# The Strassen form for the down projection of the first block's last FFN, and the memory's squares one round later

### What does this kernel compute?

```
x = x + 0.5 * swiglu(rmsnorm(x, ffn2_norm[i]), ffn2_w_gate[i], ffn2_w_up[i], ffn2_w_down[i])
swiglu(h, w_gate, w_up, w_down) = (silu(h @ w_gate) * (h @ w_up)) @ w_down      # 1024 -> 2816 -> 1024
```

### What was edited?

The last FFN of block 1 takes the Strassen form. `pe_ffn_tok` goes; the three `_ffn_sw` functions get an index q, 0 for this FFN and 1, 2 for the old users, and their semaphore counts are renumbered. Down blocks and half slots of its weights are laid out as in the second block, but the first gate and up slots stay by features. For q = 0:

- ScalarE copies a half slot's 512 columns out of PSUM (`copy_out`); DVE multiplies all of it by the token factor (`scale`); ScalarE takes the silu of the gate half in place (`silu_normed`); DVE multiplies the halves. Two buffers alternate (`silu_sw`, `silu_odd`).
- The order on DVE is factor, weight sums, product, side sum, two low parts, factor, third low part, then `second_half`, p, q, sums.
- The first round's hidden features go straight into `side0`, with the weight sums between the gate product and the rest, and TensorE's second half slot waits for them.
- The join adds half of the sum to x, and `dve_entry` waits for it.

In the first FFN three rounds are written out instead of two, and GpSimd's squares of the memory wait for the second round's h_lo.

```diff
-PEEL = 2
+PEEL = 3
-        SQUARE_STEPS = 7
+        SQUARE_STEPS, MEM_ROUND = 7, 2
...
         def pool_mem_squares(pool):
             def ready(k):
                 if k == 0:
                     pool.wait_ge(mem_loaded, 16)
+                    pool.wait_ge(ffn_hl, MEM_ROUND)
...
-        def pe_ffn_sw(pe, l, c, m_in, m_out):
+        def pe_ffn_sw(pe, q, c, m_in, m_out):
             def half(s, i3, n):
                 pe.wait_ge(lo_ready, c + s + 1 + 3 * i3)
                 if isinstance(n, int) and n == HALVES - 1:
+                    pe.wait_ge(sw_joined, JOINED * q + 2)
                 elif not isinstance(n, int) or n > 1:
+                    if q == 0:
+                        pe.wait_ge(ffn_hh, HALF0 + n)
...
             half(2, 0, 0)
+            if q == 0:
+                pe.wait_ge(fin_log, 4)
                 for t in range(2):
+                    for k in range(DT):
+                        last = pe.transpose(ps[:, 2 * t + k // 4, (k % 4) * P:(k % 4 + 1) * P], x[:, k, t * P:(t + 1) * P], ident)
+                last.then_inc(x_turned, 1)
+                pe.wait_ge(ffn_mul, HALF0 + 1)
...
             half(3, 0, 1)
+            if q == 0:
+                pe.wait_ge(x_tok_set, 1)
             down_a(0, 4, 0, True)
             down_b(0, True)
...
+            def copy_out(n, slots, v):
+                act.wait_ge(slot_used, c3 + slots)
+                act.wait_ge(ffn_mul, HALF0 + 1 if isinstance(n, int) and n < 2 else HALF0 + n)
+                act.activation(v, half_ps(n), ACT.Copy).then_inc(ffn_hh, 1)
+            def silu_normed(n, v):
+                act.wait_ge(ffn_gate, HALF0 + n + 2)
+                act.activation(v[:, 0:T], v[:, 0:T], ACT.Silu).then_inc(ffn_silu, 1)
...
             with act.Fori(1, SW - 1) as i:
+                if q == 0:
+                    copy_out(2 * i, 3 * i + 3, silu_sw)
+                    act_hi(act, c + 5, r3 + i)
+                    silu_normed(2 * i, silu_sw)
+                    three_hi(6, i)
+                    copy_out(2 * i + 1, 3 * i + 5, silu_odd)
+                    act_hi(act, c + 7, r3 + i)
+                    silu_normed(2 * i + 1, silu_odd)
...
                 p_high(i + 1, 4 + 3 * i)
                 q_high(i + 1)
                 sums_high(i + 1)
...
+            def scale(n, v):
+                dve.wait_ge(ffn_hh, HALF0 + (COPIED0.get(n, n + 1) if isinstance(n, int) else n + 1))
+                dve.tensor_tensor(pair(v), pair(v), bcast(stat[:, :], 2), ALU.mult).then_inc(ffn_gate, 1)
...
+            if q == 0:
+                dve.wait_ge(fin_factor, 4)
+                dve.wait_ge(slot_used, c3 + 2)
+                dve.tensor_tensor(pair(hidden_sw), pair(gate0_ps), bcast(stat[:, :], 2), ALU.mult).then_inc(ffn_gate, 1)
+                weight_sums(0, 4, 0)
+                dve.wait_ge(ffn_silu, HALF0 + 1)
+                dve.tensor_tensor(pair(silu_sw), pair(silu_sw), bcast(stat[:, :], 2), ALU.mult).then_inc(ffn_scaled, 1)
+                dve.wait_ge(ffn_scaled, HALF0 + 1)
+                for m in range(2):
+                    w = slice(m * T, (m + 1) * T)
+                    last = dve.tensor_tensor(side_m(side0, m), thirds(silu_sw[:, w]), thirds(ps[:, 6, w]), ALU.mult)
+                last.then_inc(ffn_mul, 1)
...
             with dve.Fori(1, SW - 1) as i:
+                if q == 0:
+                    scale(2 * i, silu_sw)
+                    weight_sums(i + 1, 6, i)
                 mul(2 * i, side_m(side, 0))
...
                 side_first(i + 1)
-                weight_sums(i + 1, 6, i)
+                if q:
+                    weight_sums(i + 1, 6, i)
                 dve_lo(dve, c + 5, r3 + i)
                 three_lo(6, i)
-                second_half(i + 1)
-                dve_lo(dve, c + 7, r3 + i)
+                if q == 0:
+                    scale(2 * i + 1, silu_odd)
+                    dve_lo(dve, c + 7, r3 + i)
+                    second_half(i + 1)
+                else:
+                    second_half(i + 1)
+                    dve_lo(dve, c + 7, r3 + i)
                 p_low(i + 1)
                 q_low(i + 1)
                 sums_low(i + 1)
...
-                    pe_ffn_tok(pe, 2 * n + 1, f2, None, 0)
+                    pe_ffn_sw(pe, 0, f2, None, 0)
```

More of the change, by code:

```diff
@@ L623, in pe_down_part @@
             return last
[L625 to L694, removed]
@@ L702, in build @@
         SW = FPAIRS - 2
-        HALVES, HALF0 = 2 * LASTF, 4 * FPAIRS
+        HALVES, HALF0 = 2 * LASTF, 3 * FPAIRS
         sums = view(0, 4, 512)
@@ L749, in down_b @@
             def down_b(i, first=False):
[L750 to L753, removed]
+                pe.wait_ge(sw_q_lo, SW * q + i + 1)
+                pe.wait_ge(sw_sums_lo, SW * q + i + 1)
+                if first and q == 0:
+                    pe.wait_ge(ffn_hh, HALF0 + 2)
+                elif first:
+                    pe.wait_ge(ffn_silu, HALF0 + (HALVES + 1) * q + 3)
                 for n, (bank, w) in enumerate(((2, 3), (BANK_M6, 2), (BANK_M5, 0), (BANK_M7, 1))):
@@ L944, in dve_ffn_sw @@
[L944 to L955 removed]
+            if q == 0:
+                dve.wait_ge(fin_factor, 4)
[5 more added lines that the diff above has]
+                dve.wait_ge(ffn_scaled, HALF0 + 1)
+                for m in range(2):
+                    w = slice(m * T, (m + 1) * T)
+                    last = dve.tensor_tensor(side_m(side0, m), thirds(silu_sw[:, w]), thirds(ps[:, 6, w]), ALU.mult)
+                last.then_inc(ffn_mul, 1)
+                three_lo(4, 0)
+                sums_low(0)
+                dve.wait_ge(ffn_mul, HALF0 + 1)
+                side_first(0, side0)
+                side_rest(0, side0)
+                p_low(0, side0)
+                scale(0, silu_sw)
+                q_low(0, side0)
+                mul(0, side_m(side, 0))
+                dve.wait_ge(ffn_mul, HALF0 + 2)
+                side_first(1)
+                dve_lo(dve, c + 5, r3)
+                scale(1, silu_odd)
+                weight_sums(1, 6, 0)
+                three_lo(6, 0)
+                second_half(1)
+                p_low(1)
+                dve_lo(dve, c + 7, r3)
+                q_low(1)
+                sums_low(1)
+            else:
+                weight_sums(0, 4, 0)
+                dve.wait_ge(slot_used, c3 + 2)
+                dve.wait_ge(ffn_silu, HALF0 + (HALVES + 1) * q + 1)
+                dve.tensor_tensor(pair(hidden_sw), pair(silu_sw), ps[:, 6:8, 256:512], ALU.mult).then_inc(ffn_mul, 1)
+                three_lo(4, 0)
+                sums_low(0)
+                mul(0, side_m(side, 0))
+                dve.wait_ge(ffn_hh, HIDDEN_HI[q])
+                side_first(0, side0)
+                side_rest(0, side0)
+                p_low(0, side0)
+                q_low(0, side0)
+                dve.wait_ge(ffn_mul, HALF0 + (HALVES + 1) * q + 2)
+                side_first(1)
+                dve_lo(dve, c + 5, r3)
+                second_half(1)
+                weight_sums(1, 6, 0)
+                three_lo(6, 0)
+                p_low(1)
+                dve_lo(dve, c + 7, r3)
+                q_low(1)
+                sums_low(1)
@@ L3202, in _pad, with _ffn @@
     return out
-def _ffn(gate, up, down, by_tokens=False):
+def _ffn(gate, up, down, by_tokens=False, by_features_first=False):
     g, u, d = _pairs(gate), _pairs(up), _accs(down)
```

287 lines of the change are left out of this document (171 added, 116 removed).

### What does the profiler show before the change?

How to read it: one execution, slowest core, us unless ns; L and a number is a source line. 1 busy time by engine, 2 the same in 40 slices (tenths; PEclk the granted TensorE clock), 3 DMA queues, 4 the chain that set the end, 5 groups by cost and what they waited for, 6 DMA issues and landing times.

```text
span 1980.8 us, 35134 instructions
## 1 busy us (share of the span) xinstructions
PE 1966.0 (99%) x14528; PEld 1855.7 (94%) x14528; DVE 1359.6 (69%) x1420; ACT 1058.3 (53%) x1124; POOL 51.7 (3%) x49
## 2 busy tenths in 40 slices
PE   8999999999999999999999999999999999999998
PEld 8999889999999999899998988999998988999997
DVE  7556676655575567776556774578887675578987
ACT  6544755444454447655434675545555674645553
POOL 2000000100010000010000000000000000000000
PEclk9999999999999999999999999999999999999999
DMA  8554544455555544336455553563554544554552
GB/s 310 178 186 171 189 175 146 169 190 191 191 210 184 187 171 182 123 116 224 185 190 186 187 184 137 211 234 143 219 197 158 208 150 170 202 207 176 202 191 106
DMA packets 52905, 363.14 MB, mean 183 GB/s; under 512 B 5960, under 2 KB 7120, under 8 KB 9808
## 3 DMA queue, kind: packets, MB, share of 16 engines
q1 hardware_dynamic: 51200, 352.99, 49.4%
q0 software_dynamic: 1616, 8.86, 1.3%
HBM read 360.76 MB, written 1.06 MB: 183 GB/s over the span
## 4 chain that ended last, share of the span: by engine, by line
PE 96%; DVE 2%; ACT 1%; DMA 1%; issue 1%; DVEq 0%; SPq 0%; ACTq 0%
PE ps L316 21%; PE ps L317 21%; PE ps L318 21%; PE ps L359 4%; PE ps L361 4%; PE ps L360 4%; PE ps L739 1%; PE ps L738 1%; PE ps L737 1%; PE ps L622 1%; PE ps L620 1%; PE ps L621 1%; PE ps L1207 1%; DMA raw<-in_slots 1%; PE ps L607 1%; PE ps L601 1%
## 5 line engine op out<-in xcount | busy, mean ns | idle before, releaser
L267 DVE TENSOR_TENSOR wlo<-raw,whi 128x2048 fp32r<-128x2048 f32 x301 | 695.0, 2312 | 313.6 <-ACT whi L262 312.8
L316 PE MATMUL ps<-in_hi,whi 128*128 128x256 f32 x3104 | 872.2, 281 | 1.3 <-DVE in_lo L1009 1.1
L317 PE MATMUL ps<-in_lo,whi 128*128 128x256 f32 x3104 | 867.4, 279 | 0.0
L318 PE MATMUL ps<-in_hi,wlo 128*128 128x256 f32 x3104 | 867.0, 279 | 0.0
L262 ACT ACTIVATE whi<-raw 128x2048 fp32r<-128x2048 f32 x304 | 579.9, 1911 | 174.2 <-PE ps L318 118.9
L316 PEld LDWEIGHTS ps<-in_hi,whi 128*128 128x128 f32 x3104 | 583.5, 188 | 5.5 <-DVE wlo L296 1.6
L317 PEld LDWEIGHTS ps<-in_lo,whi 128*128 128x128 f32 x3104 | 583.5, 188 | 2.7 <-issue 0.2
L318 PEld LDWEIGHTS ps<-in_hi,wlo 128*128 128x128 f32 x3104 | 583.7, 188 | 0.0
L316 PE MATMUL ps<-h_hi,whi 128*128 128x256 f32 x524 | 145.1, 277 | 2.7 <-DVE h_lo L1123 2.7
L318 PE MATMUL ps<-h_hi,wlo 128*128 128x256 f32 x524 | 145.0, 277 | 0.0
L317 PE MATMUL ps<-h_lo,whi 128*128 128x256 f32 x524 | 145.0, 277 | 0.0
(11 more groups left out here) (409 smaller groups left out, 2496.4 us busy)
## 6 DMA issues: line engine op xcount, KB each, us to landing
raw<-in_slots SPq DMA_DIRECT2D x330, 1024.0 KB, 4.8
ws<-in_lngb POOLq DMA_DIRECT2D x4, 1024.0 KB, 5.2
raw<-in_slots SPq DMA_DIRECT2D x12, 256.0 KB, 6.3
ws<-in_mem_t POOLq DMA_DIRECT2D x2, 1024.0 KB, 10.0
consts<-in_consts SPq DMA_DIRECT2D x1, 1536.0 KB, 9.6
consts<-in_consts POOLq DMA_DIRECT2D x1, 1472.0 KB, 7.5
x<-in_x_t SPq DMA_DIRECT2D x4, 256.0 KB, 5.1
ws<-m_rows POOLq DMA_DIRECT2D x2, 512.0 KB, 5.3
```

Source lines behind the costliest of these rows:

```text
L267: dve.tensor_tensor(wlo[:, j], raw[:, j], whi[:, j].bitcast(F32), ALU.subtract).then_inc(lo_ready, 1)
L316: pe.matmul(out, whi[:, j, o:o + n], hi, start=start, stop=False, skip_group_check=True)
L317: pe.matmul(out, whi[:, j, o:o + n], lo, start=False, stop=False, skip_group_check=True)
L318: return pe.matmul(out, wlo[:, j, o:o + n], hi, start=False, stop=stop, skip_group_check=True)
```

### How fast was the old version?

| | |
|---|---|
| profiled execution, whole / span | 1982.57 us / 1980.8 us |
| three runs, median | 1982.73 us (1980.11 to 1983.65) |
| mean granted TensorE clock | 0.999 |
| TensorE, VectorE, ScalarE, GpSimd busy | 99%, 69%, 53%, 3% of the span |
| matmuls | 14528 |

### What was predicted before the run?

TensorE, busy 99%, was taken as the bound, with DVE's 17.0 us rounds overtaking its 16.1 in the changed FFN. 1982.57 - 2.1 (squares) + 6.4 (changed FFN) = 1986.9 us, up 0.22%; forecast 1985.2 to 1988.8, range 1982.5 to 1990.0.

### Did it help?

Change in run time: +0.17%.

The changed kernel takes 1984.2 us (median of 22 runs, 1982.87 to 1987.03) where the kernel before, timed between them on the same chip, takes 1980.12 (22 runs, 1978.95 to 1985.45). The ratio is 1.0017, 95% interval [1.0011, 1.0023]: slower by 3.4 us by the ratio, 4.1 by the medians. The forecast was 1986.9, a loss of 4.3 us on the profiled execution of 1982.57, which stands 2.45 us above the median that the kernel before has here. Most of the 2.7 us by which the forecast is too high is that.

A forecast was written before the change was run, and what follows sets the result against it.

The forecast's parts named there:

- The saving of 6.3 us: Changed FFN: 21 matmuls for 24 in nine slots save TensorE 6.3 us, if it goes on without waits.
- The round: Changed FFN's loop: DVE's 15.2 us of work plus 1.8 standing still make 17.0 us, against TensorE's 16.1.
- The way in: Start of the changed FFN: TensorE waits 0.75, 0.35, 0.7, 1.5, 0.45 and 1.1 us, before six rounds of 0.9.
- restart: Each TensorE wait in the changed FFN costs about 0.08 us more at its start; 0.6 for eight.
- The way out: End of the changed FFN: low parts about 2.5 us late, 0.5 spare, so 2.0 us of TensorE waiting.
- The stage: The changed FFN as a whole: matmul saving and waits sum to +6.4 us, bounds -5.5 and +8.5.
- Rival 2: Smaller loss: hand-offs overlap more, rounds of 16.6 us, way in 1 us less; 1983.5 us (1982.5 to 1985.2), chance 0.18.
- The squares: First FFN: moving GpSimd's memory squares later takes 2.1 us off TensorE's waits, bounds -2.9 and 0.
- The exclusive lock: Skill's rule that GpSimd and two-SBUF-input DVE instructions exclude each other: DVE could lose all 10.8 us, third round 4.5 late.
- rival 3: Moved squares stall the first FFN's third round, DVE losing over 6.3 us; up to 4.5 us more, 1991.4, chance 0.06.
- Rival 1: TensorE stays the bound, the 1.8 us standstill overlapped, rounds of 16.1 us; 1976.9 us, chance 0.13.

The follow-up runs named there:

- e4: Changed kernel with VectorE's half-round join (second_half) ahead of the third slot's low part in the loop; 1978.8 us, ratio 0.9997 to the kernel before.
- e3: Changed kernel with ScalarE making the sums' high part ahead of p's and q's in the changed FFN's loop; 1979.04 us, ratio 0.9994 to the kernel before.
- e6: e4 plus, on the way in, ScalarE's slot 5 high part ahead of p's and q's and VectorE's peeled join earlier; 1976.72 us, ratio 0.9982 to the kernel before.
- e1: The Strassen part alone: changed kernel with the memory's squares back in the second round and two rounds peeled; 1985.83 us, ratio 1.003 to the kernel before.
- e2: Kernel before with only the memory's squares moved to the third round and a third round peeled; 1978.61 us, ratio 0.999.
- e7: Changed kernel with the edits of e4, e5 and e6 together; 1975.83 us, ratio 0.9981 to the kernel before.
- e5: e4 plus, on the way out, ScalarE's last silu but one and VectorE's last factor moved earlier; 1978.54 us, ratio 0.9992 to the kernel before.
- e8: Changed kernel, old order, token-factor multiplications narrowed to 8 of 256 columns, a constant for the others; 1977.12 us, ratio 0.9985 to the kernel before.

### Why was the prediction right, and where its sizes were off?

- **The saving of 6.3 us** was right: e4's rounds of 16.10 us, without a wait, are the 16.1 of the earlier trace rows.
- **The round** was forecast at 15.2 us of work and 1.8 of standing still; the trace shows 15.15 and 1.70. The mechanism is the one named, both ways: e3 and e4 undo it. Per round the loss against 16.1 is 0.75 us and not 0.9, so six rounds cost 4.5 and not 5.3 (6 x 0.9 is 5.4), the largest error of the sum. Of the difference 0.1 us lies in the standing still and 0.05 in the work. The list shows these waits as 0.32 to 0.39 us each, where 0.5 to 1.5 was expected, since it counts only about half of what such a wait costs.
- **The way in** was forecast at 0.75, 0.35, 0.7, 1.5, 0.45 and 1.1 us. The list has 0.51, 0.18, 0.54, 1.17, 0.15 and 0.75, but this is idle time behind the modelled end of a matmul; from start to start each is 0.16 longer (0.28 us of duration against a step of 0.117), 0.67, 0.34, 0.70, 1.33, 0.31 and 0.91. The places were right, each 0 to 0.2 too long; a restart adds 0.07 to 0.11 at the first matmul after each, and again a little later after most of the waits for p: 0.9 us with the way out, where 0.6 stood in the sum. That they are largely order too (e6) the prediction did not see.
- **The way out** was forecast at 2.0 and is 1.72 + 0.16.
- **The stage** was forecast at +6.4 and is +5.5, e1 by its time +5.8. Rounds and way in were 1.4 us too dear and the restarts 0.3 too cheap; that these cancel in part is luck.
- **Rival 2** (a smaller loss) has the measured time in its range, but not its mechanism. It asked for rounds of 16.6 us and 1 us less on the way in, a stage of +3.0; measured are 16.85, 0.6 less, and +5.5, which is nearer to the forecast. The base puts the time there: on 1980.12 in place of 1982.57 the forecast's range would be 1982.75 to 1986.35, and the measured time inside it. With a ratio of 1.0017 the change stays within the 0.2% to which the prediction gave 0.38, and not beyond it on the slow side, to which it gave 0.49.
- **The squares** were forecast at -2.1; e2 gives -1.4 to -2.0, and the low part 1.9 us earlier, where 1.85 was worked out. What the forecast took for fixed, the rest of the 2.7 us wait, was that execution's late DMA: in e2 and in the changed kernel the wait is gone altogether.
- **The exclusive lock** of the Trainium skill, "SBUF — State Buffer", section "SBUF: two separate sides", agrees with the rows; what was wrong is that VectorE could lose all of the 10.8 us by it. In the changed kernel the squares lie at 39.6 to 54 us:

```profile
43.66 1.30 POOL L442 TENSOR_TENSOR ws<-ws 128x512 f32<-128x512 f32 x1
44.92 1.49 POOL L439 TENSOR_TENSOR ws<-ws 128x512 f32<-128x512 f32 x1
46.49 3.23 POOL L442 TENSOR_TENSOR ws<-ws 128x512 f32<-128x512 f32 x1
48.48 0.67 DVE L1196 TENSOR_TENSOR ws<-ws,ps 128x512 f32<-128x512 f32 x1
```

  Of two instructions that meet, the later one ends about its own length (here 0.14 us less) after the end of the earlier one. VectorE's factor (0.69 us alone) starts at 43.86 and ends 0.55 us after GpSimd's sum, at 45.51. Its low part (2.29 alone) starts at 45.67 and ends 2.15 after GpSimd's square, at 48.56. GpSimd's next sum (1.30 alone) ends 1.16 after that. VectorE's product at 48.48, with one of its inputs in PSUM, isn't drawn out. So VectorE lost only the rest of the GpSimd instruction that it met, 0.96, 0.60 and 0.50 us (the last at 50.09), 2.1 in all. This is at the low end of the 1.9 to 3.8 that was forecast. GpSimd lost the greater part: its seven instructions take 14.3 us where they would take 8.0 at the shortest of their kind in this trace (1.03 a square, 1.30 a sum). The kernel before has the same: the low part of the earlier trace rows ends at 32.31, 2.16 us after the end of a GpSimd sum at 30.15. VectorE's 2.1 us is well under the 6.3 that a plain round has free, no wait of TensorE follows, and rival 3 is false.
- **Rival 1** (TensorE stays the bound) asked that the standing still be overlapped; it was false for the kernel as it is. It gave a gain of 5.7 us; e7, which overlaps it and reorders both ends as well, has 4.1.
- **The base.** The sum was made on one execution of 1982.57 us, which runs shown beside it made look typical (1980.11 to 1983.65). Over 22 runs the median is 1980.12. A forecast of a difference was right to 1 us, and the absolute time off by 2.7.

### What carries over to other kernels?

Where two in-order engines hand a value back and forth in a loop, add up the work of the fuller engine and its standing still for the other: only the sum is to be held against the bound. Before shrinking the work, look for a piece that needs nothing from the other engine (here a 2.28 us low part) and put it under the hand-off; here this turned 5.5 us lost into 0.7, with no instruction less. A change that is meant to save on the bounding engine is judged in its own stage, from one event to another that both traces have, since executions differ by more than it is worth.

### What did the runs show that was not expected?

- A short wait cost TensorE here about twice what the list says, in each of the six rounds. Around 998.50 in the changed kernel the list has 0.34; from the matmul at 997.88 to that one it is 0.62 us, 0.50 over the step of 0.117; the matmul after it comes 0.34 later where the step of its kind is 0.233; and the first narrow one after p's products (983.86 to 984.08 in the round before) is 0.10 late as well. Together 0.71 of the 0.75 us that the round lost. Why a restart costs these 0.2 us stays open.

```profile
997.88 0.28 PE L318 MATMUL ps<-in_hi,wlo 128*128 128x256 f32 x1
998.50 0.50 PE L673 MATMUL ps<-whi,in_hi 128*128 128x512 f32 x1 [0.34 <-DVE in_lo L937]
998.84 0.39 PE L674 MATMUL ps<-wlo,in_hi 128*128 128x512 f32 x1
```

- TensorE had stretches of a slower step with no wait and full granted clock. The two rows are e5 and the changed kernel in the same stretch of the same code, in that order:

```profile
410.00:490.00 80.00, 80.00 (x686) 80.00 (x685) 45.34 (x34) 33.34 (x24) 0.00 (x0) 1.00 0.54 194
```

```profile
410.00:490.00 80.00, 80.00 (x695) 80.00 (x694) 46.37 (x34) 32.71 (x24) 0.00 (x0) 1.00 0.53 190
```

  686 matmuls and 695. From h_lo to h_lo a round took 16.86 us in e5 (454.09 to 470.95) and 16.66 in the changed kernel (452.84 to 469.50); this held for seven rounds, and e8 had such a stretch in another place (about 540 to 720 us). From the h_lo at 378 us to the changed FFN's first gate product e5 and e8 took 513.9 and 514.0 us, the others 511.8 to 512.4. What sets it stays open; it wasn't tried.
